# Six modulation weight chunks of an MLP taken one at a time, a context norm moved between gate blocks, and weight splits reordered

## What was changed

Each of the stages c = 1 to 6 of the MLP now takes one modulation chunk in place of two in every second stage. A modulation's two halves add up in bank 7 across two stages, and the `up` outputs go round three banks in place of four. The context's squares, diagonals, transposes and modulation move from between `pg1.0` and `pg1.1` to between the blocks of `pg0`, with the modulation columns ahead of them. At two norms (`b` and `mlp`) splits of weights change places with the norm's transposes: `wo0.0` goes ahead of the norm of `b`, `wo1.1` on VectorE behind that of `mlp`. The last gate's VectorE work is reordered so that tile 0's residual comes before tile 1's products.

```diff
--- before.py
+++ after.py
@@ -72,7 +72,7 @@
 
 
 
-MLP_MODS = {2: 1, 4: 2, 6: 3}
+MLP_MODS = {c: ((c + 1) // 2, (c + 1) % 2) for c in range(1, 7)}
 
 
 
@@ -108,7 +108,8 @@
     for c in range(8):
         fm(f"up{c}", "w_up", c * 512, c * 512 + 512)
         if c in MLP_MODS:
-            mods(MLP_MODS[c], 1)
+            m, k = MLP_MODS[c]
+            one(f"mod{m}.{k}", "l0_w_mod", 4 * k, 4 * k + 4, 512 * m, 512 * m + 512)
         if c:
             for h in range(2):
                 one(f"down{c - 1}.{h}", "w_down", 4 * c - 4, 4 * c, h * 512, h * 512 + 512)
@@ -322,7 +323,7 @@
         self.full_n, self.empty_n = [0] * 8, [0] * 8
         self.uses = {}
         self.gemm, self.turn, self.outp = Ring(0, 1, 2, 7), Ring(4, 5), Ring(6, 7)
-        self.mod_ring, self.up_ring = Ring(2, 3, 6, 3, 6, 6, 6, 6, 3), Ring(4, 5, 6, 7)
+        self.mod_ring, self.up_ring = Ring(2, 7, 7, 7, 3, 6, 3, 6, 6, 6, 6, 3), Ring(4, 5, 6)
         self.w_used = Count(self.sem("weights_used"))
         self.freed = {}
         self.pairs = 0
@@ -604,11 +605,12 @@
         te_turn(K, (name, i), src, width, stands(i) + [(K.sem("diag"), DIAGS[name] + i + 1)], pair, K.diag(name, i))
 
 
-def te_mods(K, m, ring=None):
+def te_mods(K, m, parts=(0, 1)):
+
 
     t = K.t
-    u = te_bank(K, (ring or K.mod_ring).next(), ("mod", m))
-    for kc in range(2):
+    u = te_bank(K, K.mod_ring.next(), ("mod", m)) if 0 in parts else K.uses[("mod", m)]
+    for kc in parts:
         name = f"mod{m}.{kc}"
         w = K.raw(name)
         t.wait_ge(K.slot_in[SLOT[name]], K.slot_value[name])
@@ -778,7 +780,7 @@
                 m.then_inc(K.full[u.b], 1)
                 K.freed[chunk] = K.full[u.b], u.full
         if c in MLP_MODS:
-            te_mods(K, MLP_MODS[c], K.up_ring)
+            te_mods(K, MLP_MODS[c][0], (MLP_MODS[c][1],))
         if c:
             sl = (c - 1) % 2
             hid = [x[:, 4 * sl:4 * sl + 4, S:2 * S] for x in K.uT]
@@ -821,9 +823,14 @@
             K.freed["ple"] = K.full[u.b], u.full
     for i in range(2):
         te_turn(K, ("h", i), K.H[:, 2 + i, :], D, [(K.sem("residual_added"), 3 + i)])
-    te_tm(K, "pg0", (2, 3), lambda i: [K.turned(("h", i - 2, 1))])
     te_modulation_columns(K, 0)
-    te_tm(K, "pg1", (2, 3), lambda i: [], between=lambda: te_norm_turn(K, "um0", [K.H[:, i, :] for i in range(2)], D))
+
+    pg0 = te_tm_steps(K, "pg0", (2, 3), lambda i: [K.turned(("h", i - 2, 1))])
+    for i in range(2):
+        te_fill(pg0, 8)
+        te_norm_turn(K, "um0", [K.H[:, i, :]], D, first=i)
+    te_fill(pg0, 8)
+    te_tm(K, "pg1", (2, 3), lambda i: [])
 
 
 def te_latents(K):
@@ -1287,10 +1294,10 @@
 
     ac_attention(K, "AB", sink=lambda h: K.small_rows[:, h:h + 1], during={
         21: stats_a, 25: lambda: ac_norm_turn(K, "a", 1, [x[:, 0:4, :] for x in K.uT], dead)})
+    ac_after(K, "wo0.0")
     for i in range(2):
         ac_square(K, "b", i, o_b[i], 512, [K.taken_out(("B", "o", 2 * i + 1))])
     ac_norm_turn(K, "b", 1, [x[:, 4:8, :] for x in K.uT], dead)
-    ac_after(K, "wo0.0")
     ac_after(K, "wo1.0")
     for c in range(2):
         for i in range(2):
@@ -1323,7 +1330,7 @@
                 k0 = 4 * (c % 2) + 2 * kc
                 a.copy(K.uT[0][:, k0:k0 + 2, S:2 * S], rl.rearrange("p (f s) -> p f s", f=2)).then_inc(K.sem("hidden_hi"), 1)
         if c in MLP_MODS:
-            ac_mods(K, MLP_MODS[c])
+            ac_after(K, "mod{}.{}".format(*MLP_MODS[c]))
         if c == 8:
             a.wait_ge(K.sem("pT_in"), 16)
             a.wait_ge(*K.note["hidden", 6])
@@ -1344,12 +1351,12 @@
     for i in range(2):
         for j in range(2):
             ac_hi(K, ("h", i, j), K.uT, S + i * P, 4, 4 * j, [K.freed["ple"]])
+    for i in range(2):
+        ac_square(K, "um0", i, K.H[:, i, :], D, [(K.sem("ctx_in"), 16)])
     for c in range(2):
+        if c == 0:
+            ac_modulated_turn(K, "um0", (0,))
         ac_after(K, f"pg{c}.0")
-        if c:
-            for i in range(2):
-                ac_square(K, "um0", i, K.H[:, i, :], D, [(K.sem("ctx_in"), 16)])
-            ac_modulated_turn(K, "um0", (0, 1))
         for i in range(2):
             a.wait_ge(*K.taken_out((f"pg{c}", 2 + i)))
             gsl = half(K.gate_tm[:, i, :], c)
@@ -1359,6 +1366,7 @@
             if c:
                 ac_square(K, "post_ple", 2 * i + 1, half(K.mix[:, i, :], 1), D, [(K.sem("gate_times_ple"), 1 + i)])
         if c == 0:
+            ac_modulated_turn(K, "um0", (1,))
             ac_after(K, "pg0.1")
             for i in range(2):
                 ac_square(K, "post_ple", 2 * i, half(K.mix[:, i, :], 0), D, [(K.sem("gate_times_ple_pool"), 1 + i)])
@@ -1672,13 +1680,16 @@
     v.tensor_copy(dst, u.ps[:, 0:dst.shape[-1]] if src is None else src(u.ps)).then_inc(K.empty[u.b], 1)
 
 
-def ve_mods(K, m):
+def ve_mods(K, m, parts=(0, 1)):
     v, u = K.v, K.uses[("mod", m)]
+    if 1 not in parts:
+        ve_after(K, f"mod{m}.0")
+        return
     v.wait_ge(*K.stands(("mod", m)))
     if m:
         v.wait_ge(K.sem("mod_out"), 64 * m)
     v.tensor_copy(K.modrow[:, :], u.ps[:, 0:P]).then_inc(K.empty[u.b], 1)
-    for k in range(2):
+    for k in parts:
         ve_after(K, f"mod{m}.{k}")
 
 
@@ -1814,9 +1825,9 @@
     ve_attention(K, "AB", {"A": Result(lambda qt: K.o_tm[:, qt, 0:512], True, t5, 0, lambda h: K.small_rows[:, h:h + 1]),
                            "B": Result(lambda qt: K.o_tm[:, qt, 512:1024], False, lambda h, qt: t5(h + 8, qt), 0, None)},
                  during={25: lambda: ve_norm_turn(K, "a", 2, "g_out_a", [x[:, 0:4, :] for x in K.uT], 1)})
+    ve_after(K, "wo0.0")
     ve_norm_turn(K, "b", 2, "g_out_b", [x[:, 4:8, :] for x in K.uT], 1)
-    for chunk in ("wo0.0", "wo1.0"):
-        ve_after(K, chunk)
+    ve_after(K, "wo1.0")
     v.wait_ge(K.sem("row_g_post_mix"), 16)
     for i in range(2):
         ve_gained(K, ("wo0", i), "post_mix", i, 0, K.rowbuf[:, 0, :])
@@ -1824,8 +1835,8 @@
     for i in range(2):
         ve_gained(K, ("wo1", i), "post_mix", i, 1, K.rowbuf[:, 0, :])
         ve_residual(K, "post_mix", i, K.mix[:, i, :], [K.taken_out((f"wo{c}", i)) for c in range(2)])
+    ve_norm_turn(K, "mlp", 2, "g_pre_mlp", K.uT, 2)
     ve_after(K, "wo1.1")
-    ve_norm_turn(K, "mlp", 2, "g_pre_mlp", K.uT, 2)
     ve_mods(K, 0)
 
 
@@ -1841,7 +1852,7 @@
                 v.wait_ge(K.sem("hidden_hi"), n + 1)
                 v.tensor_tensor(lo, K.relu[:, n % 4, :].rearrange("p (f s) -> p f s", f=2), hi.bitcast(F32), ALU.subtract).then_inc(K.sem("hidden_lo"), 1)
         if c in MLP_MODS:
-            ve_mods(K, MLP_MODS[c])
+            ve_mods(K, MLP_MODS[c][0], (MLP_MODS[c][1],))
         if c == 8:
             v.wait_ge(K.sem("pT_hi"), 1)
             v.tensor_tensor(K.uT[1][:, 0:2, S:2 * S], K.pf, K.uT[0][:, 0:2, S:2 * S].bitcast(F32), ALU.subtract).then_inc(K.sem("pT_lo"), 1)
@@ -1860,28 +1871,39 @@
     ve_after(K, "ple")
     ve_turn(K, [(("h", i, j), S + i * P, 4 * j, None, None) for i in range(2) for j in range(2)], K.uT)
     v.wait_ge(K.sem("row_b_ple_gate"), 16)
-    for c in range(2):
-        ve_after(K, f"pg{c}.0")
-        if c:
-            ve_modulated_turn(K, "um0", (0, 1))
-        for i in range(2):
-            u = K.uses[(f"pg{c}", 2 + i)]
-            gate, mix = half(K.gate_tm[:, i, :], c), half(K.mix[:, i, :], c)
-            v.wait_ge(*K.stands((f"pg{c}", 2 + i)))
-            v.tensor_tensor(gate, u.ps, half(K.rowbuf[:, 0, :], c), ALU.add).then_inc(K.empty[u.b], 1)
-            if c:
-
-                v.wait_ge(K.sem("gate_open"), 3 + i)
-                v.tensor_tensor(mix, gate, half(K.ple_tm[:, i, :], c), ALU.mult).then_inc(K.sem("gate_times_ple"), 1)
-                v.wait_ge(K.sem("gate_times_ple"), 1 + i)
-                v.wait_ge(K.sem("row_g_post_ple"), 16)
-                v.tensor_tensor(gate, mix, half(K.rowbuf[:, 1, :], c), ALU.mult).then_inc(K.sem("ple_gained"), 1)
-                if i:
-                    ve_after(K, "pg1.1")
-                ve_residual(K, "post_ple", i, K.gate_tm[:, i, :], [(K.sem("ple_gained"), 1 + i), (K.sem("ple_gained_pool"), 1 + i)])
-        if c == 0:
-            ve_after(K, "pg0.1")
-            ve_modulation_columns(K, 0)
+    ve_modulation_columns(K, 0)
+
+    def gate(c, i):
+        u = K.uses[(f"pg{c}", 2 + i)]
+        v.wait_ge(*K.stands((f"pg{c}", 2 + i)))
+        v.tensor_tensor(half(K.gate_tm[:, i, :], c), u.ps, half(K.rowbuf[:, 0, :], c), ALU.add).then_inc(K.empty[u.b], 1)
+
+    def times_ple(i):
+
+        g_, mix = half(K.gate_tm[:, i, :], 1), half(K.mix[:, i, :], 1)
+        v.wait_ge(K.sem("gate_open"), 3 + i)
+        v.tensor_tensor(mix, g_, half(K.ple_tm[:, i, :], 1), ALU.mult).then_inc(K.sem("gate_times_ple"), 1)
+        v.wait_ge(K.sem("gate_times_ple"), 1 + i)
+        v.wait_ge(K.sem("row_g_post_ple"), 16)
+        v.tensor_tensor(g_, mix, half(K.rowbuf[:, 1, :], 1), ALU.mult).then_inc(K.sem("ple_gained"), 1)
+
+    def residual(i):
```

(22 more changed lines are left out.)

## The computation

```python
    # first block, cut to the end of it
    h = h + rmsnorm(mix, g_post_mix[i])
    v_ = rmsnorm(h, g_pre_mlp[i])
    a = relu(v_ @ w_up[i])                      # 1024 x 4096
    h = h + rmsnorm((a * a) @ w_down[i], g_post_mlp[i])
    gate = sigmoid(h @ w_ple_gate[i] + b_ple_gate[i])
    h = h + rmsnorm(gate * (p[i] @ w_ple_proj[i]), g_post_ple[i])
    # second block, for each of two layers; latents start as h, the context as ctx
    shift_l, scale_l, gate_l = split(silu(c) @ w_mod + b_mod, 3)        # w_mod 1024 x 3072
    shift_c, scale_c, gate_c = split(silu(c_ctx) @ w_mod + b_mod, 3)
    u_lat = rmsnorm(h_lat, norm) * (1 + scale_l) + shift_l
    u_ctx = rmsnorm(h_ctx, norm) * (1 + scale_c) + shift_c
    y_lat, y_ctx = mixer(u_lat, u_ctx, ...)
    h_lat, h_ctx = h_lat + gate_l * y_lat, h_ctx + gate_c * y_ctx
```

## The kernel as it stood

| | |
|---|---|
| median of 3 runs | 1183.45 us (1180.0 to 1184.04) |
| the profiled execution's own time | 1186.65 us |
| its span in the profile | 1185.3 us |
| mean granted TensorE clock | 0.932 of full speed |
| TensorE matmul busy | 1017.5 us, 86% |
| VectorE busy | 557.2 us, 47% |
| ScalarE busy | 417.3 us, 35% |
| GpSimd busy | 212.3 us, 18% |
| read from HBM | 132.04 MB, 112 GB/s over the span |
| on the chain that ended last | PE 64%, DVE 11%, ACT 9%, DMA 6% |

### Profiler output for the unedited kernel

One profiled execution on the slowest core, in us unless ns is written; L12 is line 12 of the kernel. 1 busy time (PEld: TensorE's weight loads), 2 busy tenths in 40 slices (PEclk: granted clock), 3 DMA queues, 4 the chain that ended last, 5 costly groups with the idle time before them and its releaser, 6 DMA issues.

```text
span 1185.3 us, 15065 instructions
## 1 busy us (share of the span) xinstructions
PE 1017.5 (86%) x6174; PEld 834.6 (70%) x6174; DVE 557.2 (47%) x850; ACT 417.3 (35%) x690; POOL 212.3 (18%) x292
## 2 busy tenths in 40 slices
PE   5899779898979877976999898888899879898976
PEld 5786669787869667844788666556678758676865
DVE  3756454343434554214544844443644423655653
ACT  4345334242333455214531222222224345212442
POOL 2500031101010133320001100000423001740002
PEclk8999989999999888988998889989899999999989
DMA  9633064465655421323004343313422242113040
GB/s 302 220 108 107 4 216 163 135 226 174 211 174 182 161 74 33 101 72 106 1 3 134 132 143 107 107 36 107 143 72 73 90 142 72 36 64 115 1 142 35
DMA packets 83801, 134.11 MB, mean 113 GB/s; under 512 B 4858, under 2 KB 42668, under 8 KB 83477
## 3 DMA queue, kind: packets, MB, share of 16 engines
q1 hardware_dynamic: 79520, 120.54, 30.8%
q0 software_dynamic: 3456, 9.13, 2.3%
q10 hardware_dynamic: 756, 3.48, 0.8%
HBM read 132.04 MB, written 1.10 MB: 112 GB/s over the span
## 4 chain that ended last, share of the span: by engine, by line
PE 64%; DVE 11%; ACT 9%; DMA 6%; issue 5%; POOL 4%; ACTq 0%; POOLq 0%; SPq 0%; DVEq 0%
PE banks L515 27%; PE banks L679 8%; PE banks L776 5%; ACT w_hi L1140 5%; PE banks L797 5%; DVE w_lo L1619 5%; PE banks L666 4%; PE banks L558 4%; PE banks L647 3%; PE banks L654 2%; PE banks L593 2%; DMA wraw<-in_w_down 2%; DVE uT_lo L1632 1%; POOL arena L2470 1%; PE banks L619 1%
## 5 line engine op out<-in xcount | busy, mean ns | idle before, releaser
L1619 DVE TENSOR_TENSOR w_lo<-wraw,w_hi 128x2048 fp32r<-128x2048 f32 (+3 forms) x75 | 176.4, 2353 | 233.6 <-ACT w_hi L1140 233.6
L1140 ACT CAST w_hi<-wraw 128x2048 fp32r<-128x2048 f32 (+3 forms) x75 | 139.4, 1859 | 214.0 <-PE banks L515 109.0
L515 PE MATMUL banks<-w_hi,uT_hi 128*128 128x512 f32 (+2 forms) x400 | 159.3, 398 | 19.8 <-DVE w_lo L1619 11.3
L515 PE MATMUL banks<-w_lo,uT_hi 128*128 128x512 f32 (+2 forms) x400 | 154.9, 387 | 0.0
L515 PE MATMUL banks<-w_hi,uT_lo 128*128 128x512 f32 (+2 forms) x400 | 154.9, 387 | 0.0
L515 PE MATMUL banks<-uT_hi,w_hi 128*128 128x256 f32 (+1 forms) x264 | 95.4, 361 | 17.7 <-DVE arena L2201 7.0
L515 PEld LDWEIGHTS banks<-w_hi,uT_hi 128*128 128x128 f32 x400 | 77.9, 195 | 35.2 <-issue 16.5
L515 PE MATMUL banks<-uT_lo,w_hi 128*128 128x256 f32 (+1 forms) x264 | 91.2, 346 | 0.0
L515 PE MATMUL banks<-uT_hi,w_lo 128*128 128x256 f32 (+1 forms) x264 | 91.0, 345 | 0.0
L515 PEld LDWEIGHTS banks<-w_hi,uT_lo 128*128 128x128 f32 x400 | 77.5, 194 | 14.3
L515 PEld LDWEIGHTS banks<-w_lo,uT_hi 128*128 128x128 f32 x400 | 78.1, 195 | 12.7
(11 more groups left out here) (264 smaller groups left out, 1924.6 us busy)
## 6 DMA issues: line engine op xcount, KB each, us to landing
wraw<-in_l_w_in SPq DMA_DIRECT2D x26, 1024.0 KB, 5.2
wraw<-in_l_w_mod SPq DMA_DIRECT2D x21, 1024.0 KB, 5.1
wraw<-in_w_up SPq DMA_DIRECT2D x12, 1024.0 KB, 6.1
wraw<-in_w_down SPq DMA_DIRECT2D x10, 1024.0 KB, 5.5
wraw<-in_l_w_out SPq DMA_DIRECT2D x8, 1024.0 KB, 5.1
wraw<-in_w_in SPq DMA_DIRECT2D x6, 1024.0 KB, 9.1
H<-in_w_down SPq DMA_DIRECT2D x6, 1024.0 KB, 5.6
H<-in_w_up SPq DMA_DIRECT2D x4, 1024.0 KB, 5.5
```

The lines of the kernel that those rows point to most:

```text
L515: m = t.matmul(u.ps[:, 0:n], l[x], r[y], start=(kc + k + j == 0), stop=(kc == kparts - 1 and k == kn - 1 and j == 2))
L1140: a.copy(K.halves(name)[0], K.raw(name)).then_inc(K.sem("weights_hi"), 1)
L1619: v.tensor_tensor(lo, K.raw(name), hi.bitcast(F32), ALU.subtract).then_inc(K.sem("weights_lo"), 1)
```

## Forecast, written ahead of the run

TensorE was taken to limit the MLP as long as landing slots refill, which pairs of modulation chunks break. Savings of 24 (MLP), 5 (gate) and 1 (norms) sum to 30 us: predicted 1153 us, range 1143 to 1167.

## On the chip

The edit saved 3.4% of the run time.

The changed kernel takes 1143.82 us (median of 4 runs, 1143.03 to 1144.73), beside 1183.74 us for the kernel before (median of 4): a ratio of 0.9656, 95% interval 0.9636 to 0.9676, so 3.4% faster. The profiled execution has a span of 1143.4 us, beside 1185.3. The medians differ by 39.9 us and the two spans by 41.9; the kernel before was profiled in an execution of 1186.65 us, 2.9 above its median.

What follows compares the result with a forecast made beforehand.

Steps and rivals of the forecast that it cites:

- all three terms of the sum: Savings forecast for the whole kernel: 24 us in the MLP, 5 in the gate, 1 at the norms, together 30.
- The MLP, 24 us forecast: MLP: single modulation chunks in place of pairs win back 24 of about 28 us of waiting and low clock.
- the discount: MLP: three pairs were priced at about 28 us, but only 24 were expected back.
- five loads of 5.5 us, one after another: MLP: strictly serial loads lose 3.8 us in each of six stages, 23 in all, giving about 1172 us.
- The other way: MLP: every single chunk starves products as a pair did, six stalls of 9.4 us, 1206 us; slower given 0.02.
- The gate, 5 us forecast: Gate: context's squares, diagonals and turns get products beside them behind `pg0`; about 4 us of transposes stay, 5 come off.
- The norms, 1 us forecast: Norms of `b` and `mlp`: the moved weight splits are worth 1 or 2 us in all, counted as 1.

## Looking back

### Why the prediction was right, and where its sizes were off

Forecast were 1153 us, 30 less than before, in a range of 1143 to 1167; measured 1143.8, 39.9 less. Direction and mechanism were right. In the traces all three terms of the sum were too small, so that no error made up for another and the time came to lie within 1 us of the edge of the range.

**The MLP, 24 us forecast, 28.0 measured.** The main cause of the whole result is that the modulation chunks no longer hold two of the three landing slots at once. It was worked out before the run that a pair costs 9.2 to 9.7 us, three pairs 28, and then 24 were counted on, 4 held back with no row behind them. The 28 are what the two traces show, and the discount is the size that was off: after the change TensorE is idle for 0.1 us of the MLP. With the MLP part of the change alone the kernel took 1159.6 us in place of 1184.7, and its MLP 188.6 us in place of 216.5. By these whole times the part gives 25.2 us (22 to 30), which would fit 24 as well as 28; the kernel before was traced once, and the MLP takes 187.4 to 188.6 us in all six traces without the stall. With the pairs left where they were and one more landing slot for the second chunk of each, it took 1159.3 us, so the slots, and not the bytes of a stage, nor the number of chunks used together, nor the PSUM banks, made the loss. In the kernel before three projection chunks had to follow one another through one slot, each turn 9.3 to 10.5 us for a product group of 5.5 to 5.9, and the loads for the two slots freed by the pair stood behind them in the one order of issue.

Of the 28 us, 21.0 were idle time of TensorE and 7.0 were the same products taking longer, on the lower clock behind each wait: after 4.7 us without a product the granted clock was 0.50 for the next 3.7 us. The Trainium skill, "TensorE: Matmul & The Clock Gate", Part 1, says that an idle array falls to 1.2 GHz and a busy one is given 2.4; the trace agrees, with 0.50 behind the wait and 1.00 before it. Reading a stall as the length of a period less the work in it, as the prediction did, takes in both parts; the wait rows alone (12.9 + 8.1 us) would have missed the 7.

**The two ways to a worse time.** One was that five loads of 5.5 us, one after another, need 27.5 us in a stage of 23.7, so that 23 us are lost. Loads overlap: in the changed kernel the loads of modulations into `H`, of which those in the MLP go out right behind another, land after 7.7 us (median of 7), where loads of modulations into `H` took 5.0 before; and in one stretch of 5.9 us the kernel before, with three loads in flight, took in 365 GB/s. So two loads together need less than two after each other, and the changed MLP takes in 213 GB/s on average with no product waiting. The Trainium skill, "DMA: Bandwidth & Descriptors", section "Measured", gives 6.15 us for a transfer of 1 MB issued from GpSimd; here 1 MB issued from SyncE lands 5.1 to 5.4 us after its issue in the changed kernel's `up` and `down`, less than that, and the measured time is the one to reckon with. The other way, that each single chunk stalls the products as a pair did, which was the prediction's strongest objection, would have needed a stall in six stages; the chain shows none.

**The gate, 5 us forecast, 7.5 measured.** The stretch from the last `down` product to the last transpose of `um0` took 69.35 us and takes 61.85; with the gate's part taken back it took 69.4. TensorE runs the same 243 instructions in it, busy for 52.1 us before and 50.6 after, so 6.0 of the 7.5 us are waiting and 1.5 go with the clock, 0.85 in the mean before and 0.89 after. The forecast took the 17.4 us from the end of `pg1.0` to the last gate's first bias, of which the context's squares, diagonals and turns would find products beside them. The wait of 5.5 us for the diagonals is gone, two context transposes of 1.95 us each stay, as forecast (about 4), and a wait of 3.6 us for the split of `pg1.1` is new. From the first `pg0` product to that bias it took 36.2 us and takes 31.2, the 5 us forecast, but this agreement is in part luck: before, all products of `pg1` were done at the bias; now 12 of them, 2.7 us, come behind it. What the forecast left out lies behind the bias: from there to the last transpose 19.5 us before and 16.9 now, those 12 products included. TensorE waited 5.6 us there for a split and then worked at a clock of 0.50; now it waits 1.4 and 1.1 us and keeps 1.00. With tile 0's residual put back ahead of tile 1's bias, and nothing else, this part took 18.6 us in one execution, so up to 1.7 us come from that order. The rest, 0.9, wasn't separated.

**The norms, 1 us forecast, 3.1 measured.** The split of `wo0.0` fell into time in which ScalarE and VectorE had waited for the attention's last output and for the transposes, and it no longer stands between them and the second half of the output projection: TensorE's wait there fell from 5.65 to 2.16 us, and the clock in the 3.8 us behind it rose from 0.59 to 1.00. With this move alone, beside the MLP's, the stretch from the last attention output to the first `up` product took 40.1 us in place of 42.8; with the second move too 39.3 to 39.6. The prediction sized these from no row.

**What stays open.** 0.95 us of the two spans' difference lie before the change acts and 2.4 us after it, in code that is the same. Neither has a cause that is shown. Behind the gate it took 723.3 to 724.6 us in the five traces with the old gate and 722.15 and 723.9 in the two with the new one, so the 2.4 can't be told from the scatter between executions.

### What to carry to other kernels

A buffer in a prefetch ring costs by how long it is held, not by the bytes or the work in it: count how many of the ring's slots the next few items hold at one time, and spread the items that are held until use and give little work, or land them beside the ring. Where loads are issued in one order, a slot that comes free early gains nothing while an earlier load in that order waits for another slot. To price a stall, take the period less the work in it at full speed, since the wait rows leave out what the lower clock takes behind each wait.

### What the runs showed of the hardware that was not expected

Two 1 MB loads in flight cost each other little. In the changed kernel a load of `up` went out at 200.39 us and one of a modulation at 200.81:

```profile
200.39 0.37 SPq L2554 DMA_DIRECT2D wraw<-in_w_up  x1
200.81 0.58 SPq L2554 DMA_DIRECT2D H<-in_l_w_mod  x1
...
H<-in_l_w_mod SPq DMA_DIRECT2D x7, 1024.0 KB, 7.7
```

With 7.7 us to landing for the second, 2 MB come in 8.1 us (about 259 GB/s), beside 1 MB in 5.0 to 5.4 us (about 200 GB/s) for most loads alone; one alone took 6.2. The reason can be seen in slices of 1 us: for a single load issued at 213.46 us in the kernel before the five slices from 213.4 on show 0, 74, 391, 410 and 174 GB/s, with the landing at 218.45; with the two above in flight five slices in a row (202.4 to 207.4) show 359 to 395. So nearly half of a single load's time is time in which few bytes move, and a second load fills it. A stage of 24.5 us that used six chunks left TensorE without a wait, at 231 GB/s.
